# Sums of squares from the transposed input, rows loaded last, and a new order of the softmax steps

**Profile.** The page is one execution under the profiler, slowest core; times in us unless marked ns, Lnnn a source line. Parts: engine busy times, 40 slices in busy tenths (PEclk is TensorE's granted clock), DMA queues, the critical chain, the costliest instruction groups (busy, mean ns, idle before and its releaser), DMA issues.

```text
span 248.7 us, 2977 instructions; the slowest of 8 cores (245.0 to 248.7 us)
## 1 busy us (share of the span) xinstructions
PE 228.3 (92%) x1156; PEld 187.9 (76%) x1156; DVE 171.7 (69%) x210; ACT 130.6 (53%) x149; POOL 10.7 (4%) x24
## 2 busy tenths in 40 slices
PE   7799989947999988999999999899999999999890
PEld 7487768817768787999998878688888888868670
DVE  0655972959389675337553789999987887786932
ACT  2745606525173243462316469964876677675512
POOL 2000023200000000000001010000000000000002
PEclk9999999975999999999999999999999999999998
DMA  4999999930500799984008999999999999999002
GB/s 113 325 226 284 340 349 290 382 124 1 167 3 3 206 277 335 331 289 171 0 0 210 316 327 335 361 332 331 356 333 343 352 339 353 337 311 302 7 0 84
DMA packets 11822, 59.31 MB, mean 239 GB/s; under 512 B 1824, under 2 KB 1952, under 8 KB 6944
## 3 DMA queue, kind: packets, MB, share of 16 engines
q1 hardware_dynamic: 11808, 59.13, 72.9%
HBM read 58.60 MB, written 0.52 MB: 238 GB/s over the span
## 4 chain that ended last, share of the span: by engine, by line
PE 65%; DMA 15%; DVE 10%; SPq 3%; issue 3%; ACT 2%; POOLq 0%; POOL 0%; DVEq 0%
PE PS L883 13%; PE PS L885 12%; PE PS L884 12%; PE PS L889 9%; DMA dn_raw<-w_dn 8%; DMA xo<-x_own 8%; PE PS L948 4%; PE PS L971 3%; PE PS L1069 3%; DVE gu_low L765 2%; SPq L248 2%; PE PS L996 2%; DVE prob L655 1%; PE PS L1062 1%; PE PS L984 1%
## 5 line engine op out<-in xcount | busy, mean ns | idle before, releaser
L765 DVE TENSOR_TENSOR gu_low<-gu_raw,gu_high 128x2048 fp32r<-128x2048 f32 x22 | 50.0, 2288 | 6.4 <-ACT gu_high L486 6.2
L486 ACT CAST gu_high<-gu_raw 128x2048 fp32r<-128x2048 f32 x22 | 41.9, 1914 | 19.3 <-DMA gu_raw<-w_gu 15.5
L883 PE MATMUL PS<-gu_high,h2T_hi 128*128 128x512 f32 x80 | 31.4, 392 | 1.3 <-DVE gu_low L765 1.1
L885 PE MATMUL PS<-gu_high,h2T_lo 128*128 128x512 f32 x80 | 31.2, 390 | 0.0
L884 PE MATMUL PS<-gu_low,h2T_hi 128*128 128x512 f32 x80 | 31.1, 389 | 0.0
L832 DVE TENSOR_TENSOR dn_low<-dn_raw,dn_high 128x2048 fp32r<-128x2048 f32 x11 | 25.2, 2290 | 4.3 <-ACT dn_high L505 4.3
L883 PE MATMUL PS<-xT_hi,wk_high 128*128 128x512 f32 x60 | 24.4, 406 | 1.3 <-DVE wk_low L584 0.8
L505 ACT CAST dn_high<-dn_raw 128x2048 fp32r<-128x2048 f32 x11 | 21.0, 1912 | 7.6 <-DMA dn_raw<-w_dn 7.5
L885 PE MATMUL PS<-xT_hi,wk_low 128*128 128x512 f32 x60 | 23.5, 391 | 0.0
L884 PE MATMUL PS<-xT_lo,wk_high 128*128 128x512 f32 x60 | 23.4, 390 | 0.0
L883 PEld LDWEIGHTS PS<-gu_high,h2T_hi 128*128 128x128 f32 x80 | 15.0, 188 | 5.2 <-issue 1.4
(11 more groups left out here) (160 smaller groups left out, 420.5 us busy)
## 6 DMA issues: line engine op xcount, KB each, us to landing
gu_raw<-w_gu SPq DMA_DIRECT2D x22, 1024.0 KB, 19.1
dn_raw<-w_dn SPq DMA_DIRECT2D x11, 1024.0 KB, 16.5
xn<-x_all SPq DMA_DIRECT2D x8, 512.0 KB, 19.0
wo_raw<-w_out SPq DMA_DIRECT2D x4, 1024.0 KB, 11.9
xT_raw<-x_cols SPq DMA_DIRECT2D x7, 512.0 KB, 11.6
wq<-w_q SPq DMA_DIRECT2D x4, 512.0 KB, 15.9
wu<-w_u SPq DMA_DIRECT2D x4, 512.0 KB, 4.7
wv<-w_v SPq DMA_DIRECT2D x1, 2048.0 KB, 11.1
```

What stands on the lines that cost most here:

```text
L486: nc.scalar.copy(gu_high[c % 2][:, ks, :], gu_raw[c % GU_SLOTS][:, ks, :]).then_inc(gu_hi, 1)
L765: nc.vector.tensor_tensor(gu_low[c % GU_SLOTS][:, ks, :], gu_raw[c % GU_SLOTS][:, ks, :], gu_high[c % 2][:, ks, :].bitcast(F32), ALU.subtr ...
L883: nc.tensor.matmul(dst, a_hi, b_hi, start=start, stop=False)
L885: return nc.tensor.matmul(dst, a_lo, b_hi, start=False, stop=stop)
```

**Timings so far.**

| | before |
|---|---|
| median of the runs | 253.03 us (252.21 to 278.8, 3 runs) |
| profiled execution | 250.47 us |
| its slowest core's span | 248.7 us (cores 245.0 to 248.7) |
| busy TensorE / VectorE / ScalarE / GpSimd | 228.3 / 171.7 / 130.6 / 10.7 us |
| granted TensorE clock, in tenths, 40 slices | `9999999975999999999999999999999999999998` |

**Task.**

```python
h = rms_norm(x, norm1_g)                      # x: 1024 rows of 1024, f32
q, k, v, u = split(h @ w_in)                  # 4 heads of 2 x 64 for q and k, 128 for v; u: 512 pool channels
attn = softmax(q1 k1^T) - lam * softmax(q2 k2^T)      # causal, per head
a = rms_norm(attn @ v, subln_g) * (1 - lam0)
p = pool_scale * (causal_multiscale_mean(u) - u) @ pool_w
x = x + concat(a, p) @ w_out
h2 = rms_norm(x, norm2_g)
out = rms_norm(x + (silu(h2 @ w_gate) * (h2 @ w_up)) @ w_down, final_g)   # D_FF = 2816
```

**Modification.** The squares are taken of xT_raw on ScalarE, tile by tile between the high passes, and added over the eight tiles on VectorE; TensorE sums over the partitions with eight matmuls against ones. The rows xn are loaded after the weights of queries and keys, rows 6 and 7 only after all keys. hTo moves from VectorE to GpSimd, the scaling of the last two row tiles from VectorE to ScalarE. TensorE's list takes queries before the keys of head 2, and puts parts of keys between scores. The passes with low operands come last in each step of the first keys. Tiles are placed anew in SBUF, and the keys become one tile for each half; a pass that scales half of head 2 no longer waits for both halves.

```diff
-        xT_lo = at("xT_lo", RA, [KD, SEQ], F32R)
+        xT_lo = [at(f"xT_lo{k}", RB + 24 * KIB + k * 4 * KIB if k < 2 else RA + k * 4 * KIB, [SEQ], F32R) for k in range(KD)]
...
+        sq = [at(f"sq{k}", RB + (32 + 4 * k) * KIB if k < 6 else RD + (k - 6) * 4 * KIB, [SEQ]) for k in range(KD)]
...
             load_wk23(2)
+            load_wq(0)
             sp.dma_start(qpos[:, 0:1], q_pos).then_inc(qpos_here, 16)
-            for t in range(NT):
-                load_x(t)
-            load_wq(0)
+            load_wq(1)
+            load_wk23(3)
             sp.dma_start(lam_in[:, :, :], lam).then_inc(consts_here, 16)
             sp.dma_start(sub_gain[:, 1:2], subln_col).then_inc(consts_here, 16)
-            load_wq(1)
-            load_wk23(3)
             load_wq(2)
             load_wq(3)
+            for t in range(SPLIT):
+                load_x(t)
...
             sp.wait_ge(k_mm, 2 * H)
+            for t in range(SPLIT, NT):
+                load_x(t)
             for i in range(4):
                 sp.dma_start(wo_raw[:, WO_PARTS[i], :], w_out[:, WO_PARTS[i], :]).then_inc(wo_here[i], 16)
...
-            def root(ss, ms, rs, n, done):
-                link(nc.gpsimd.tensor_scalar(ms, ss, 1.0 / n, NORM_EPS, ALU.mult, ALU.add))
-                nc.gpsimd.tensor_tensor(rs, ms, mhalf[:, 0:ms.shape[-1]], ALU.pow).then_inc(done, 1)
-
+            gp.wait_ge(xo_here, 16)
+            gp.wait_ge(g1_here, 16)
+            nc.gpsimd.tensor_tensor(hTo[:, :, :], xo[:, :, :], g1c[:, :].rearrange("p (k o) -> p k o", o=1).to_broadcast([P, KD, OWN]),
+                                    ALU.mult).then_inc(hto_ready, 1)
+
+            def root_x(i):
+                ts = slice(4 * i, 4 * i + 4)
+                gp.wait_ge(ms_x_ready, 1)
+                nc.gpsimd.tensor_tensor(rs_x[:, ts], ms_x[:, ts], mhalf[:, 0:4], ALU.pow).then_inc(pow_x, 1)
+
+            root_x(0)
             gp.wait_ge(ms_o_ready, 1)
             nc.gpsimd.tensor_tensor(rs_c[0:OTILE, :], ms_o[0:OTILE, :], mhalf[0:OTILE, 0:2], ALU.pow).then_inc(pow_o, 1)
-            for ts in (slice(0, 4), slice(4, 6), slice(6, 8)):
-                gp.wait_ge(sq_x_a, ts.stop // 2)
-                gp.wait_ge(sq_x_v, ts.stop // 2)
-                root(ss_x[:, ts], ms_x[:, ts], rs_x[:, ts], D, pow_x)
+            root_x(1)
...
-            def square_x(t):
-                i = t // 2
+            def square_xt(k):
+                nc.scalar.activation(sq[k][:, :], xT_raw[:, k, :], ACT.Square).then_inc(sq_x, 1)
+
+            def high_h(t):
                 act.wait_ge(x_here[t], 16)
-                if i >= 2:
-                    act.wait_ge(sq_x_a, i - 1)
-                nc.scalar.activation(sq_junk[i % 2][:, :], xn[:, t, :], ACT.Square, accum_out=ss_x[:, t:t + 1]).then_inc(sq_x_a, 1)
-
-            def high_h(t):
-                act.wait_ge(pow_x, rooted(t))
+                act.wait_ge(pow_x, t // 4 + 1)
                 nc.scalar.activation(xn_hi[:, t, :], xn[:, t, :], ACT.Copy, scale=rs_x[:, t:t + 1]).then_inc(hn_hi, 1)
+
+            def late_h(t):
+                act.wait_ge(x_here[t], 16)
+                act.wait_ge(pow_x, t // 4 + 1)
+                nc.scalar.activation(xn[:, t, :], xn[:, t, :], ACT.Copy, scale=rs_x[:, t:t + 1]).then_inc(hn_late, 1)
...
-            for i in range(1, 4):
-                high_wk01(i)
-                high_xt(2 * i + 1)
-                high_xt(2 * i + 2)
+            high_wk01(1)
+            high_xt(3)
+            square_xt(2)
+            high_xt(4)
+            square_xt(3)
+            high_wk01(2)
+            high_xt(5)
+            square_xt(4)
+            high_xt(6)
+            square_xt(5)
+            high_wk01(3)
+            high_xt(7)
+            square_xt(6)
+            high_xt(8)
+            square_xt(7)
+            square_xt(0)
+            square_xt(1)
             act.wait_ge(xo_here, 16)
             nc.scalar.activation(xo_sq[:, :, :], xo[:, :, :], ACT.Square).then_inc(sq_o, 1)
             high_wk23(2)
-            square_x(0)
+            copy_rs(0)
             copy_rs_own()
-            square_x(2)
-            square_x(4)
-            high_h(0)
-            square_x(6)
-            high_h(1)
-            copy_rs(0)
+            copy_rs(1)
             high_wk23(3)
-            copy_rs(1)
             act.wait_ge(lam_ready, 1)
             nc.scalar.activation(lam_exp[:, :], lam_sum[:, :], ACT.Exp).then_inc(lam_a, 1)
+            exps(0)
+            high_h(0)
+            high_h(1)
+            exps(1)
             high_h(2)
-            exps(0)
+            high_t(0)
             high_h(3)
-            exps(1)
+            exps(2)
             high_h(4)
-            high_t(0)
+            high_t(1)
             high_h(5)
-            exps(2)
-            high_t(1)
+            high_t(2)
             exps(3)
-            high_t(2)
+            for t in range(SPLIT, NT):
+                late_h(t)
             high_t(3)
...
             def low_xt(n):
                 k, cols = xt_part(n)
                 ve.wait_ge(xt_hi, n + 1)
-                nc.vector.scalar_tensor_tensor(out=xT_lo[:, k, cols], in0=xT_raw[:, k, cols], scalar=g1c[:, k:k + 1],
+                if k >= 2:
+                    ve.wait_ge(sq_x, squared(k))
+                nc.vector.scalar_tensor_tensor(out=xT_lo[k][:, cols], in0=xT_raw[:, k, cols], scalar=g1c[:, k:k + 1],
                                                in1=xT_hi[:, k, cols].bitcast(F32), op0=ALU.mult,
                                                op1=ALU.subtract).then_inc(xt_lo, 1)
...
+            def add_squares(to, k):
+                ve.wait_ge(sq_x, max(squared(to), squared(k)))
+                if sums[0]:
+                    ve.wait_ge(sum_x, sums[0])
+                nc.vector.tensor_tensor(sq[to][:, :], sq[to][:, :], sq[k][:, :], ALU.add).then_inc(sum_x, 1)
+                sums[0] += 1
+
+            sums = [0]
...
-            for i in range(1, 4):
-                low_wk01(i)
-                low_xt(2 * i + 1)
-                low_xt(2 * i + 2)
-            ve.wait_ge(xo_here, 16)
-            nc.vector.tensor_tensor(hTo[:, :, :], xo[:, :, :], g1c[:, :].rearrange("p (k o) -> p k o", o=1).to_broadcast([P, KD, OWN]),
-                                    ALU.mult).then_inc(hto_ready, 1)
+            low_wk01(1)
+            low_xt(3)
+            low_xt(4)
+            low_wk01(2)
+            low_xt(5)
+            add_squares(2, 3)
+            low_xt(6)
+            low_wk01(3)
+            add_squares(2, 4)
+            low_xt(7)
+            add_squares(2, 5)
+            low_xt(8)
+            add_squares(2, 6)
+            add_squares(0, 7)
+            add_squares(0, 1)
+            add_squares(0, 2)
             ve.wait_ge(sq_o, 1)
             link(nc.vector.tensor_tensor(xo_sq[:, 0:4, :], xo_sq[:, 0:4, :], xo_sq[:, 4:8, :], ALU.add))
             link(nc.vector.tensor_tensor(xo_sq[:, 0:2, :], xo_sq[:, 0:2, :], xo_sq[:, 2:4, :], ALU.add))
             nc.vector.tensor_tensor(xo_sq[:, 0, :], xo_sq[:, 0, :], xo_sq[:, 1, :], ALU.add).then_inc(sum_o, 1)
+            ve.wait_ge(sx_mm, 1)
+            nc.vector.tensor_scalar(ms_x[:, :], bank(SX_BANK)[:, 0:NT], 1.0 / D, NORM_EPS, ALU.mult, ALU.add).then_inc(ms_x_ready, 1)
             low_wk23(2)
             ve.wait_ge(so_mm, 1)
             nc.vector.tensor_scalar(ms_o[0:OTILE, :], bank(SO_BANK)[0:OTILE, 0:2], 1.0 / D, NORM_EPS, ALU.mult,
                                     ALU.add).then_inc(ms_o_ready, 1)
-            square_x(1)
             ve.wait_ge(qpos_here, 16)
             ve.wait_ge(kpos_set, 1)
             nc.vector.tensor_scalar(mask[:, :], kpos[:, :], qpos[:, 0:1], MASKED, ALU.is_gt, ALU.mult).then_inc(mask_ready, 1)
-            square_x(3)
-            square_x(5)
-            low_h(0)
-            square_x(7)
-            low_h(1)
-            scaled_q(0, 0)
             scaled_kt(0, 0)
             scaled_kt(1, 0)
-            for t in range(SPLIT, NT):
-                late_h(t)
+            scaled_q(0, 1)
             scaled_kt(0, 1)
             scaled_kt(1, 1)
             ve.wait_ge(consts_here, 16 * 2)
...
             ve.wait_ge(lam_ready, 1)
             ve.wait_ge(mask_ready, 1)
             mask_max(0)
-            scaled_q(1, 1)
-            scaled_kt(2, 0)
-            scaled_kt(2, 1)
             low_wk23(3)
             ve.wait_ge(lam_a, 1)
             link(nc.vector.tensor_scalar(neg_lam[:, 1:2], lam_exp[:, 1:2], -LAMBDA_INIT, None, ALU.add))
             link(nc.vector.tensor_tensor(neg_lam[:, 0:1], neg_lam[:, 1:2], lam_exp[:, 0:1], ALU.subtract))
+            scaled_kt(2, 0)
+            mask_max(1)
             combine(0)
-            mask_max(1)
             scaled_q(2, 3)
-            low_h(2)
-            low_h(3)
             combine(1)
             low_t(0)
+            low_h(0)
+            scaled_kt(2, 1)
+            low_h(1)
             mask_max(2)
-            low_h(4)
+            low_h(2)
             scaled_kt(3, 0)
             combine(2)
```

(98 more changed lines are left out.)

**Estimate beforehand.** TensorE's work in order was taken to set the pace up to attention times rows; 8.3 - 3 - 1.3 - 1 + 0.6 + 2 = 5.6 us gained, reaching the end, gave 247.4 us, range 243.8 to 251.5.

**Effect.** The kernel now needs 1.3% more time.

The change made the kernel slower: 255.88 us (median of 4 runs, 255.41 to 267.04) against 252.63 (the three runs above and a fourth), ratio 1.0128 with a 95% interval of 1.0086 to 1.017. In some runs, as that of 267.04 us here, some cores were granted a lower clock and took longer, and ratios given with an interval leave these runs out.

A forecast was written before the change was run, and what follows sets the result against it.

The forecast's parts named there:

- The old waits and the slow work around them, 8.3 us: TensorE's waits for scaled keys (2.16 us) and scaled queries (2.81), with slow queries and scores around them: nearly all goes.
- TensorE idles about 3 us for the seven additions of the squares, the eight row sums cost 1.3, the clock perhaps 1: After the first keys: TensorE waits about 3 us for VectorE's additions, row sums add 1.3, lower clock for queries perhaps 1.
- 0.6 us from the earlier end of the keys, 2 from smaller waits around transposes and pool inputs: Two smaller gains on TensorE before attention times rows: keys end 0.6 us earlier, waits around transposes and pool inputs shrink 2.
- An addition takes 1.2 us, and the last one ends near 34.3: VectorE's seven additions: about 1.2 us each, three fitting between low passes, the last placed near 34.3 us.
- The low clock behind the new wait, with ScalarE's late rows holding up the last transposes, as the way to the other side (254 us): Row sums through first scores at lower clock, last transposes held by ScalarE: gain eaten, 254 us; slower overall given 0.07.
- The later DMA stretch moves forward with attention: DMA, full from slice 21 on, starts only after attention, so it moves forward with it and the 5.6 us gain reaches the end.

**Why the prediction was wrong.**

The forecast was 247.4 us, a gain of 5.6; measured were 255.88 us against 252.63, a loss of 1.3%. The main cause: the change put two new waits on TensorE, one for the sums of squares (6.09 us on the slowest core, with half clock behind it) and one for wv, the weights of the values (3.57 us), and they cost more than the old waits that it removed. Two edits shorten them: hTo, the scaled rows that the queries are made from, made on ScalarE instead of GpSimd, and 1 MB of w_out loaded behind wv. With these and nothing else the change took 255.97 us where the kernel before took 260.35 and the unedited change 261.76 (all at a lower granted clock of TensorE).

- *The old waits and the slow work around them, 8.3 us, go nearly all.* Right. The scores run without a wait in 1.99 us, and 32 queries take 3.84 us instead of 6.46. But from the end of the first keys to attention times rows TensorE of the slowest core idled 7.0 us, where it had idled 7.9: one set of waits was traded for another.
- *TensorE idles about 3 us for the seven additions of the squares, the eight row sums cost 1.3, the clock perhaps 1.* This step failed, by its sizes. On the slowest core the wait was 6.09 us, the row sums took 3.57, the first 16 query records 3.76 where a core at full clock took 2.03, the next 2.48 instead of 1.95. The 1.3 was misread, too: the profile keeps two records for each such matmul, so the four in 0.42 us were two, and eight come to 1.7, near the 1.95 at full clock. That is 6.09 + 3.57 + 1.73 + 0.53 = 11.9 us where 5.3 had been set down, 6.6 more; it turns the expected 5.6 us gain at the start of attention times rows into a loss of 1.0, and measured was one of 0.65 (96.30 us against 95.65).
- *0.6 us from the earlier end of the keys, 2 from smaller waits around transposes and pool inputs.* Of the 0.6, 0.5 is seen (31.55 us against 32.03), and of the 2 about 1.0: from 65 us to attention times rows TensorE idled 0.8 us, before 1.8. So that the sum above comes so near to the measured 0.65 is in part luck.
- *An addition takes 1.2 us, and the last one ends near 34.3.* The first is true of all but one VectorE pass per core. The sum treated hTo's move from VectorE to GpSimd as free for VectorE, but while GpSimd multiplied, one VectorE pass took 3.77 to 3.79 us instead of about 1.25, on all 8 cores, and on the slowest core the last addition ended at 37.6 us, 3.3 late, of which the stretched pass is 2.5. The move saved VectorE a pass of 1.76 us and cost it 2.5. With hTo on ScalarE no pass was stretched, and the kernel took 259.52 us (0.989 of the kernel before) instead of 261.76.
- The Trainium skill, in "SBUF — State Buffer", section "SBUF: two separate sides", says that VectorE with two SBUF inputs and GpSimd share a port pair under an exclusive lock, so that whichever comes second is fully blocked. By that rule the trace agrees: the stretched addition ended 1.1 us after GpSimd's instruction. On another core two VectorE passes went first, kept their 1.28 and 1.22 us, and GpSimd took 4.76 us, where the shortest in this run took 2.85; the pass behind them then took 3.77.
- *The low clock behind the new wait, with ScalarE's late rows holding up the last transposes, as the way to the other side (254 us).* The first half came true: behind the wait the granted clock fell on seven of the eight cores, on the slowest to 0.50, the 1.2 GHz level. The second half did not: ScalarE's late rows held nothing up; the last transposes waited 0.8 us, for VectorE.
- *The later DMA stretch moves forward with attention, so the gain reaches the end.* The stretch behind the values did follow them (114.7 us from the last of them to the end, 115.9 before). What was missed lies ahead of it, the load of wv, for which the sum had no term: it is issued behind the last pool-input matmul and behind w_out. The change put two row tiles (1 MB) ahead in the same queue, and the last transposes ahead of the last pool inputs, so that wv was issued 2.8 us later (2.2 of them by this order, on every core, and 0.65 with attention) and landed 6.0 us later (110.9 us against 104.9), while TensorE wanted it at 107.4 instead of 106.5. The wait and the lower clock behind it (0.63) turned 0.65 us of delay at the start of this part into 6.1 at its last matmul for the values (138.9 us against 132.8). With 1 MB of w_out moved behind wv, no core waited over 0.35 us for it, and the time fell from 261.76 to 259.4 us. The order of transposes and pool inputs was not tried by itself.

The cores tell the same story in one run: the core that waited 1.7 us for the row sums, kept its clock and waited at most 0.3 us for wv ended at 242.1 us, ahead of the fastest core before (245.0); the one with 6.1 and 3.6 us ended at 253.6. What the change with both waits shortened would take at the full clock was not measured, nor what the low clock behind the first wait costs at the end: idle matmuls that kept the clock up took about as much time as it gave back.

**What to carry to other kernels.**

Work that is moved to GpSimd to relieve VectorE is not off VectorE's path if both run at once: here the multiplication moved to GpSimd stalled a VectorE pass for 2.5 us, more than the 1.76 us that it had taken on VectorE. And when loads are put later, follow everything behind them in the same queue to the instruction that needs it, and ask what releases the issue: here wv had 1.6 us to spare on the slowest core, and it landed 6.0 us later. A wait put ahead of TensorE's light work can show twice in the timeline, once as idle time and once at a lower clock behind it, as on seven of the eight cores here (row sums of 3.25 to 3.58 us, against 1.95 where the clock held).

**What the runs showed of the hardware.**

- A GpSimd multiplication of 128x1536 took 2.75 to 5.02 us over 32 cores in four runs (VectorE: 1.76), and on each core one VectorE pass took 3.77 to 3.79 us instead of about 1.25; with the multiplication on ScalarE none did.
- Sixteen records of matmuls with one column took 1.84 to 1.95 us at the full clock and 3.57 at half, about as much as sixteen of 128 columns (1.95 to 2.03 and 3.76).
- GpSimd's power of 128x4 values took 1.94 us the first time and 1.00 the second, ahead of the spreading of the roots.
- The same kernel before took 252.63 us in one set of runs and 260.35 in another. Its cores' mean granted clock was 0.97 to 0.99 in the profiled run of the first and 0.90 to 0.96 in the runs of the second, where dense stretches of the edited kernels were granted 0.81 to 0.95.
